# Parameter loads, y's low parts, activation splits and the last store moved in a one-core hybrid decoder layer

**Trace summary.** How to read it: one execution, slowest core, us unless ns; L and a number is a source line. 1 busy time by engine, 2 the same in 40 slices (tenths; PEclk the granted TensorE clock), 3 DMA queues, 4 the chain that set the end, 5 groups by cost and what they waited for, 6 DMA issues and landing times.

```text
span 1153.1 us, 22631 instructions
## 1 busy us (share of the span) xinstructions
PE 1141.2 (99%) x8685; PEld 1120.0 (97%) x8685; DVE 769.6 (67%) x1147; ACT 442.2 (38%) x915; POOL 557.7 (48%) x540
## 2 busy tenths in 40 slices
PE   9999999999999999999999999999999999999996
PEld 7899999999999999999999999999999999999996
DVE  4355546456455576689777777776878777777856
ACT  6422413413324433453333333334553443544414
POOL 0154233252251240124233242322899899999992
PEclk9999999999999999999999999999999999999998
DMA  6431221311202042154534435336972544454314
GB/s 205 133 109 40 60 72 42 88 54 37 84 29 57 30 137 84 47 150 169 182 116 147 148 123 182 111 130 228 298 253 88 183 148 133 144 185 147 93 38 147
DMA packets 154296, 139.79 MB, mean 121 GB/s; under 512 B 6842, under 2 KB 118179, under 8 KB 154205
## 3 DMA queue, kind: packets, MB, share of 16 engines
q1 hardware_dynamic: 149071, 135.50, 36.8%
q10 hardware_dynamic: 5134, 3.05, 0.9%
HBM read 98.07 MB, written 40.47 MB: 120 GB/s over the span
## 4 chain that ended last, share of the span: by engine, by line
PE 97%; DMA 1%; DVE 1%; issue 0%; ACT 0%; SPq 0%; DVEq 0%; ACTq 0%
PE pair L1911 19%; PE pair L1912 18%; PE pair L1913 18%; PE pair L1695 8%; PE pair L1697 8%; PE pair L1696 8%; PE pair L1888 3%; PE pair L1890 3%; PE pair L1889 3%; PE pair L1754 1%; PE pair L1755 1%; PE pair L1757 1%; PE pair L1805 1%; PE pair L1800 1%; PE pair L1814 1%; PE pair L1802 1%
## 5 line engine op out<-in xcount | busy, mean ns | idle before, releaser
L1911 PE MATMUL pair<-m_hi,dn_hi 128*128 128x258 f32 (+2 forms) x896 | 255.3, 285 | 0.4 <-DVE hid L1663 0.3
L1911 PE MATMUL pair<-b_hi,up_hi 128*128 128x258 f32 x896 | 254.8, 284 | 0.0
L1912 PE MATMUL pair<-b_lo,up_hi 128*128 128x258 f32 x896 | 253.6, 283 | 0.0
L1912 PE MATMUL pair<-m_lo,dn_hi 128*128 128x258 f32 (+2 forms) x896 | 253.6, 283 | 0.0
L1913 PE MATMUL pair<-m_hi,dn_lo 128*128 128x258 f32 (+2 forms) x896 | 253.3, 283 | 0.0
L1913 PE MATMUL pair<-b_hi,up_lo 128*128 128x258 f32 x896 | 252.1, 281 | 0.0
L1695 PE MATMUL pair<-x_hi,w_both 128*128 128x344 f32 (+2 forms) x576 | 188.8, 328 | 0.0
L1697 PE MATMUL pair<-x_hi,w_both 128*128 128x344 f32 (+2 forms) x576 | 184.3, 320 | 0.0
L1696 PE MATMUL pair<-x_lo,w_both 128*128 128x344 f32 (+2 forms) x576 | 184.2, 320 | 0.0
L1663 DVE TENSOR_TENSOR hid<-pair,hid 128x516 f32<-128x516 f32 (+2 forms) x194 | 124.6, 642 | 76.4 <-PE pair L1913 74.3
L1911 PEld LDWEIGHTS pair<-b_hi,up_hi 128*128 128x128 f32 x896 | 169.2, 189 | 2.0 <-issue 0.2
(11 more groups left out here) (214 smaller groups left out, 2167.8 us busy)
## 6 DMA issues: line engine op xcount, KB each, us to landing
m_raw<-m_dram SPq DMA_DIRECT2D x56, 516.0 KB, 4.8
m_dram<-hid SPq DMA_DIRECT2D x64, 258.0 KB, 2.8
up_raw<-w_up_dram SPq DMA_DIRECT2D x32, 512.0 KB, 5.0
dn_raw<-w_down_dram SPq DMA_DIRECT2D x128, 128.0 KB, 2.4
w_raw<-w_in_dram SPq DMA_DIRECT2D x28, 512.0 KB, 3.7
m_dram<-hid SPq DMA_DIRECT2D x16, 774.0 KB, 4.0
h_dram<-hid SPq DMA_DIRECT2D x8, 516.0 KB, 3.1
h_in<-h_dram SPq DMA_DIRECT2D x16, 258.0 KB, 5.8
```

The source lines that it names most:

```text
L1911: m_.matmul(to, shs[k], mhs[k], start=STARTS[i] and k == 0, stop=False, skip_group_check=more)
L1912: m_.matmul(to, shs[k], mls[k], start=False, stop=False, skip_group_check=more)
```

**Timings so far.**

| what | value |
|---|---|
| device time, median of three | 1154.47 us |
| the profiled execution: its time, its span | 1154.86 us, 1153.1 us |
| TensorE matmuls (PE) busy | 1141.2 us (99%) |
| VectorE (DVE) busy | 769.6 us (67%) |
| GpSimd (POOL) busy | 557.7 us (48%) |
| ScalarE (ACT) busy | 442.2 us (38%) |
| mean granted TensorE clock | 0.997 |
| PE's share of the chain that ended last | 97% |
| PE busy in the stretch 0 to 9 us | 7.24 us |
| PE busy in the stretch 830 to 1140 us | 309.67 us |
| PE busy in the stretch 1140 us to the end | 3.76 us |

**Computes.**

```python
def layer(h, pos, conv_prev, ret_prev, norm_mix, w_in, conv_w, w_out,
          norm_mlp, w_up, w_down, ret_fn):
    hn = rmsnorm(h, norm_mix)
    z = hn @ w_in                                   # 1024 -> 3584 columns
    u_in, c_gate, b_gate, q, k, v, g = jnp.split(z, SPLITS, axis=-1)
    conv_y, conv_state = causal_conv3(conv_prev, c_gate * u_in, conv_w)
    y_conv = b_gate * conv_y
    q = rotary(q, pos); k = rotary(k, pos) * (QK_DIM ** -0.5)
    o, ret_state = ret_fn(q, k, v, ret_prev)        # retention, 4 heads, chunks of 128
    y_ret = head_rmsnorm(o).reshape(Bsz, T, RET_WIDTH) * jax.nn.silu(g)
    h = h + jnp.concatenate([y_conv, y_ret], axis=-1) @ w_out
    hn2 = rmsnorm(h, norm_mlp)
    h = h + jnp.square(jax.nn.relu(hn2 @ w_up)) @ w_down    # 1024 -> 4096 -> 1024
    return h, conv_state, ret_state
...
y_prompt = rmsnorm(hp, norm_final)[:, N_META:]
y_sample = rmsnorm(hs, norm_final)
```

**Modification.** The three loads of parameters that the first tile doesn't need (`norm_mlp`, `conv_w`, `cache_conv`) go from ScalarE's queue to SyncE's, behind the four pieces of the value weights and ahead of tile 1 of x. The meta tokens come in one load. One dummy matmul fewer runs ahead of the first transposes. VectorE signals the low parts of y after each instruction, three per half of the rows, and TensorE's first output group waits at three places instead of two. In the down stage two steps of `MID_HIGH` for block 0 come earlier, and the last square of the up stage and the scaling that it needs are done one step later. The last half store is issued by ScalarE instead of SyncE.

```diff
--- before.py
+++ after.py
@@ -106,7 +106,7 @@
     return c0, c0 + HALF
 
 
-MID_HIGH = ({11: 0, 13: 1, 15: 2, 17: 3, 20: 4, 22: 5, 24: 6}, {4: 0, 6: 1, 8: 2, 12: 3, 15: 4, 19: 5, 22: 6})
+MID_HIGH = ({11: 0, 13: 1, 15: 2, 17: 3, 20: 4, 21: 5, 22: 6}, {4: 0, 6: 1, 8: 2, 12: 3, 15: 4, 19: 5, 22: 6})
 MID_LOW = ({12: 0, 15: 1, 17: 2, 19: 3, 22: 4, 24: 5, 26: 6}, {6: 0, 9: 1, 12: 2, 16: 3, 19: 4, 23: 5, 26: 6})
 
 
@@ -127,7 +127,7 @@
     return START[t], START[t] + TW
 
 
-WARM = (8, 3)
+WARM = (7, 3)
 
 
 
@@ -461,6 +461,9 @@
             load_v(1)
             load_v(2)
             load_v(3)
+            sp.dma_start(prm_raw[GMLP:GMLP + KT, :], io["norm_mlp"].rearrange("l (k p) -> (l k) p", p=P)).then_inc(prm_in, 16)
+            sp.dma_start(prm_raw[CW:CW + 12, :], io["conv_w"].rearrange("l r (c p) -> (l r c) p", p=P)).then_inc(prm_in, 16)
+            sp.dma_start(prm_raw[CACHE:PROWS, :], io["cache_conv"].rearrange("l b r (c p) -> (l b r c) p", p=P)).then_inc(prm_in, 16)
             load_x(1)
             load_x(2)
             for i in range(3, XT):
@@ -636,9 +639,7 @@
                     sp.dma_start(io["y_sample"].rearrange("b s d -> (b s) d"), y[n - SAMPLES:n, :]).then_inc(y_stored[i % 4], 16)
                 elif i == len(FINAL) - 1:
                     r0 = HALF * l + c0
-                    for part in range(2):
-                        sp.wait_ge(f_ready, i + 1 + part)
-                        sp.dma_start(io["y_prompt"][0, r0:r0 + n, CH * part:CH * part + CH], y[0:n, CH * part:CH * part + CH]).then_inc(y_stored[i % 4], 16)
+                    sp.dma_start(io["y_prompt"][0, r0:r0 + n, 0:CH], y[0:n, 0:CH]).then_inc(y_stored[i % 4], 16)
                 else:
                     r0 = HALF * l + c0
                     sp.dma_start(io["y_prompt"][0, r0:r0 + n, :], y[0:n, :]).then_inc(y_stored[i % 4], 16)
@@ -746,7 +747,7 @@
                     g.tensor_tensor(sums[3][:, :], a12, sums[1][:, :], ALU.subtract).then_inc(up_sums, 1)
 
             pool.wait_ge(main_done, G_OUT)
-            pool.wait_ge(ylo_done, 4)
+            pool.wait_ge(ylo_done, 6)
             for n in range(KT):
                 residual(n)
             pool.wait_ge(w_ready, U_OUT + KT)
@@ -822,12 +823,8 @@
                 s.activation(dst[:, dst_slot, :], w_raw[:, slot, :], ACT.Copy).then_inc(w_high, 1)
 
 
-            act.dma_start(x_raw[0:META, 0, 0:CH], meta[:, 0:CH]).then_inc(x_half, 16)
+            act.dma_start(x_raw[0:META, 0, :], meta).then_inc(x_half, 16)
             act.dma_start(prm_raw[GMIX:GMIX + KT, :], io["norm_mix"].rearrange("l (k p) -> (l k) p", p=P)).then_inc(mix_in, 16)
-            act.dma_start(x_raw[0:META, 0, CH:D], meta[:, CH:D]).then_inc(x_in[0], 16)
-            act.dma_start(prm_raw[GMLP:GMLP + KT, :], io["norm_mlp"].rearrange("l (k p) -> (l k) p", p=P)).then_inc(prm_in, 16)
-            act.dma_start(prm_raw[CW:CW + 12, :], io["conv_w"].rearrange("l r (c p) -> (l r c) p", p=P)).then_inc(prm_in, 16)
-            act.dma_start(prm_raw[CACHE:PROWS, :], io["cache_conv"].rearrange("l b r (c p) -> (l b r c) p", p=P)).then_inc(prm_in, 16)
 
             act.sem_inc(state_out, 16)
             act.sem_inc(S_out, 16)
@@ -864,7 +861,7 @@
 
                 if i == 0:
                     act.wait_ge(x_half, 32)
-                act.wait_ge(x_in[i % 3], 16 * (i // 3 + 1) + 16 * (i % 3 == 0) + 16 * (i == XT - 1))
+                act.wait_ge(x_in[i % 3], 16 * (i // 3 + 1) + 16 * (i == XT - 1))
                 s.activation(q_dec[0:rows, 0:D], x_raw[0:rows, i % 3, :], ACT.Square, accum_out=ssq_x[0:rows, i:i + 1]).then_inc(ssqx_done, 1)
                 act.wait_ge(ssqx_done, i + 1)
                 if i == 0:
@@ -1150,7 +1147,7 @@
                     else:
                         for wi, j in AHEAD.get(7 * q + i, ()):
                             down_split(wi, j)
-                    if q == 0 and i == 5:
+                    if q == 0 and i == 6:
                         squared(LASTU, 3)
 
             for i in range(len(FINAL)):
@@ -1170,6 +1167,10 @@
                     act.wait_ge(frstd_done, i + 1)
                 s.activation(std_f[0:rows, i % 2:i % 2 + 1], ssq_f[0:rows, i % 2:i % 2 + 1], ACT.Sqrt, scale=1.0 / D,
                              bias=(eps_p if i == FIRST_LATE else eps)[0:rows, :]).then_inc(fstd_done, 1)
+            END = len(FINAL) - 1
+            l, c0, c1 = FINAL[END]
+            act.wait_ge(f_ready, END + 2)
+            act.dma_start(io["y_prompt"][0, HALF * l + c0:HALF * l + c1, CH:D], y_out[END % 4][0:c1 - c0, CH:D]).then_inc(y_stored[END % 4], 16)
 
         @block.vector
         def _(dve):
@@ -1265,8 +1266,7 @@
                 c0, c1 = cols(l)
                 dve.wait_ge(yhi_done, count)
                 for k0, k1 in parts:
-                    ins = d.tensor_tensor(y_lo[:, k0:k1, c0:c1], y_raw[:, k0:k1, c0:c1], y_hi[:, k0:k1, l, :], ALU.subtract)
-                ins.then_inc(ylo_done, 1)
+                    d.tensor_tensor(y_lo[:, k0:k1, c0:c1], y_raw[:, k0:k1, c0:c1], y_hi[:, k0:k1, l, :], ALU.subtract).then_inc(ylo_done, 1)
 
             def head(h, last):
                 own = [0]
@@ -1663,7 +1663,7 @@
                         d.tensor_tensor(to, src, to, ALU.add).then_inc(dn_read, 1)
                     if q == 0 and 1 <= i < 5:
                         mid_low(5 + (i - 1) // 2, (i - 1) % 2)
-                    if q == 0 and i == 4:
+                    if q == 0 and i == 5:
                         scaled(LASTU, 3)
                     if q == 1 and i < 4:
                         mid_sum(LASTU, i)
@@ -1704,7 +1704,7 @@
                 c0, c1 = tok(i)
                 rows = c1 - c0
                 if i:
-                    pe.wait_ge(x_in[i % 3], 16 * (i // 3 + 1) + 16 * (i % 3 == 0) + 16 * (i == XT - 1))
+                    pe.wait_ge(x_in[i % 3], 16 * (i // 3 + 1) + 16 * (i == XT - 1))
                 if i >= 2:
 
                     pe.wait_ge(xlo_done, 2 * i - 2)
@@ -1714,7 +1714,7 @@
                     if i == 0 and k == 4:
                         pe.wait_ge(mix_in, 16)
                         m_.transpose(SMP_B[:, 0:KT], prm_raw[0:KT, :], ident[0:KT, 0:KT]).then_inc(prm_t, 1)
-                        pe.wait_ge(x_in[0], 32)
+                        pe.wait_ge(x_in[0], 16)
                     ins = m_.transpose(XT_B[i % 2][k // 4][:, P * (k % 4):P * (k % 4) + rows], x_raw[0:rows, i % 3, P * k:P * k + P], ident[0:rows, 0:rows])
                     if k % 4 == 3:
                         ins.then_inc(xT_done, 1)
@@ -1880,8 +1880,8 @@
                     pe.wait_ge(h_done, gi - 2)
                 for t in range(2):
                     for idx, k in enumerate(K_ORDER):
-                        if n == 0 and t == 0 and idx in (0, KT - 1):
-                            pe.wait_ge(ylo_done, 2 * l + (1 if idx == 0 else 2))
+                        if n == 0 and t == 0 and idx in (0, HEADS - 1, KT - 1):
+                            pe.wait_ge(ylo_done, 3 * l + (0, HEADS - 1, KT - 1).index(idx) + 1)
                         sh, sl = w_hi[:, n % 2, P * k:P * k + P], w_lo[:, n % 2, P * k:P * k + P]
                         mh, ml = y_hi[:, k, l, TQ * t:TQ * t + TQ], y_lo[:, k, c0 + TQ * t:c0 + TQ * t + TQ]
                         to = out_pair(gi)[:, t, 0:TQ]
```

**Forecast.** TensorE, busy for 99% of the span, was taken to bound the kernel. Gains of 0.3 + 0.2 + 0.4 + 0.2 + 0.4 = 1.5 us, less about 0.2 us, gave 1.3 us, or 1153.2 us; range 1151.6 to 1154.9 us.

**Effect.** The kernel now needs 0.63% more time.

The changed kernel takes 1162.03 us and the kernel before 1154.25 us (medians of six each). One of the six executions of the changed kernel was slow (1229.70 us, mean granted clock 0.845, against 1160.17 to 1162.54 us and 0.994 to 0.997 in the others) and is left out of the ratio: 1.0063 times as long, 95% interval 1.0049 to 1.0077. That is about 7.3 us slower, where 1.3 us less was forecast.

A forecast was written before the change was run, and what follows sets the result against it.

The forecast's parts named there:

- counted as a small gain: Down stage: only 0.3 us of waiting at line 1911 was there to be had; 0.2 us counted as saved.
- can only win: Whole kernel: with no matmul changed but one dummy, gains only where TensorE stands idle or at the chain's ends.
- the value weights would land 0.3 us sooner: Start: parameter loads leave the time in which the value weights move and ScalarE's queue gets shorter; 0.3 us gained.
- the clock, which was given 0.2 us of gain: Start: first products run 0.79 and 0.43 us against 0.24 later; earlier doubling of the pace gives 0.2 us on average.
- its slower case: Start: idle TensorE keeps its slow pace, 0.2 us more for some fourteen products, and transposes stall; 1157.5 us; slower 0.07.
- The other half: Start, within the way to 1157.5 us: the later load of x stalls the transposes behind it; no separate size.
- the 0.2 us taken off for it: Start: tile 1 of x is loaded some 1.2 us later, three issues of 0.4 us; about 0.2 us lost.
- The 0.4 us of waiting for y's low parts: Middle, line 1888: the wait goes since the first three blocks are signalled by themselves; 0.4 us gained.
- The last half store from ScalarE: End: idle ScalarE issues it once VectorE is done, near 1148.7 us, not held up by the first half; 0.4 us gained.

**Why the prediction was wrong.**

**The main cause is the one that the prediction counted as a small gain.** It took the moved steps of the activation splits in the down stage for something that can only fill an idle gap of 0.3 us, and counted 0.2 us saved. What the moved entry did was to place a ScalarE instruction that waits for a transfer ahead of one that TensorE waits for. The split of operand 5 went from step 22 to step 21. Step 21 is the first step of a product, and in these first steps ScalarE also copies the accumulator a1 out of a bank that TensorE needs again two steps later. In the kernel's text the split comes first. Its operand was issued by SyncE only at 842.2 us, behind four loads of `h_in`, and ScalarE waited for it until 847.1 us; the copy started at 848.1 us instead of about 842 us, TensorE stood still for 5.3 us and ran 18 matmuls at about half pace behind that (1.8 us more). With the two table entries put back (22 and 24 instead of 21 and 22) the kernel took 1156.46 us instead of 1162.03 us. With these two entries alone in the kernel before it took 1161.67 us, as much as the whole change. With the entries as changed and only the copy placed ahead of the split it took 1155.21 us, while ScalarE stood idle nearly as long, 5.33 us against 5.93 us. So it is the order of the two on one engine, and neither the early step nor the late transfer by itself.

The Trainium skill, PSUM — Partial Sum Buffer, section "Engine vs sequencer instructions", says that the queues of ScalarE, VectorE and GpSimd are strictly first in, first out. The trace agrees: the ready copy did not pass the waiting split.

**The step that failed.** The prediction argued that nothing but one dummy matmul is added or removed, so the change "can only win" where TensorE stands idle. This holds for work, not for order: an instruction moved on a helper engine can open a wait that wasn't there. The profile before held the warning: ScalarE's 3.92 us wait for this very transfer, at 846.25 us, with the copy of a1 at 841.43 us, right ahead of it. Any step at or before the copy had to put a wait of that size in front of it. The sum looked at TensorE's waits alone, where this one was not yet to be seen, and so it had 0.2 us of gain in place of some 7 us of loss.

**The start: two terms wrong, 0.5 us won in the forecast, 1.1 us lost in the trace.** That the value weights would land 0.3 us sooner with the parameter loads out of their way did not come: 6.00 us against 5.99 us. Over the executions profiled, the weights took 4.9 to 6.5 us with the loads moved and 4.4 to 6.0 us with them in their old place, so whatever the change does is lost in that scatter. And the clock, which was given 0.2 us of gain, went the other way: TensorE was idle for 1.8 us and the first tile's products took 0.43 us from 9.7 to 13.3 us. The prediction named this as one half of its slower case, at 0.2 us more for some fourteen products; it was nine of them here. The other half, transposes stalled by the later load of x, did not happen: that load was issued at 6.65 us against 4.60 us, 2.05 us later and not 1.2 us, but TensorE never waited for it, so the 0.2 us taken off for it were not lost either.

**The small gains came about nearly as counted.** The 0.4 us of waiting for y's low parts is gone. The last half store from ScalarE gave 0.3 us, counted as 0.4.

**What stays open.** With the table entries back the kernel is still 1.0014 times the kernel before, 1.8 us. Eight dummy matmuls instead of seven (1155.11 us), six more dummies behind the transposes (1155.25 us), or the loads put back (1154.01 us) each bring it within the uncertainty of the kernel before. But the profiles don't tie this to the idle time: the clock stayed up after 2.6 us of idling with eight dummies and was down after 2.6 us with seven, and it fell at 11.2 us after 1.4 us with the added ones. Nor need it all be the start: the kernel with the copy ahead of the split has the same start, seven dummies and moved loads, and took 1155.21 us, and in the profile with only the table put back 1.6 of the 3.7 us over the kernel before were lost later, in the down stage. Whether the place of the loads, the dummies or something in the down stage makes the rest of 1.8 us is not settled; it is a small part of the loss.

**What to carry to other kernels.**

Before moving an instruction on a helper engine, list what stands behind it in that engine's order and which of these TensorE waits for; then look up when the moved one's input lands. If it lands after the moment at which the follower used to run, the wait is passed on from that moment, less the slack that TensorE has there, however idle the engine is in total (ScalarE was busy for 38% of this kernel). And where two instructions share a step, the one that frees a bank goes ahead of the one that waits for a transfer: here this one swap was worth over 6 us.

**What the runs showed of the hardware beyond what was expected.**

The stall of TensorE cost more than its length: behind 5.3 us without a matmul the granted clock was 0.50, the level of 1.2 GHz, for 3.8 us, and 18 matmuls took 4.0 us instead of 2.2 us, 1.8 us more. With the table entries changed in the kernel before, a wait of 4.9 us was followed by 18 matmuls in some 4 us at a granted clock of 0.50 too.

At the start the clock is a matter of the execution. Kernels whose code is the same up to the down stage differed: with the loads moved and seven dummy matmuls, slow products of the first tile lasted until 13.3 us in the changed kernel and until 15.5 us with only the table put back, and there were none with the copy first. With the loads in their old place and eight dummies they lasted until 10.2 us in the kernel before, and there were none with only the table entries changed in it. The Trainium skill, TensorE: Matmul & The Clock Gate, section "What's actually happening", says that the number of slow matmuls at a kernel's start varies from run to run, and the traces here agree. The length of the idle time before the first weights does not decide it alone: with the table put back, TensorE idled from 6.8 to 9.4 us with eight dummies and with seven alike, and the granted clock from 9 to 15 us was 1.00 with eight and 0.50 with seven. The pace of the products has to be read beside the clock: in the kernel before the granted clock reads 1.00 from 9 us on, while the second product still took 0.43 us.
